# Level inverse on half the columns, queries by token, forget sums in fp32r halves, and a new plan of fill

## The diff under test

- Inverse: the products `tn` and `qn` move 32 of the 64 columns of each head and chunk, and the additions after them take half as many elements (strided). `y1` stays whole.
- Queries: the four tiles of queries were made with the weights as the stationary operand and 128 tokens moving; now the tokens are stationary and 512 query columns move, one accumulation, one copy by ScalarE, then four transposes by TensorE and one copy by VectorE.
- Forget sums: `logf` is written twice into a wide tile, so the sums come out at rows 0 to 7 and again at 32 to 39; ScalarE rounds all to fp32r, VectorE replaces the second set with the remainder. The product that adds them to the scores is now fp32r.
- The plan `BESIDE` is laid anew for all three engines. The file holds further definitions of `BESIDE` ahead of the one shown; the last one is in force. The lines of the old plan are left out.

```diff
...
+BESIDE = {
+    "pe": """0: f; 1: f_turn; 3: k.0.0 k.0.1 k.0.2; 5: k.0.3 k.1.0 k.1.1 k.1.2 k.1.3 k.2.0 k.2.1 k.2.2 k.2.3
+        k.3.0; 7: k.3.1 k.3.2 k.3.3; 9: q.0 q.1 q.2; 10: q.3; 11: q_turn; 13: v.0.0; 14: v.0.1 v.0.2 v.0.3
+        v.1.0; 16: v.1.1 v.1.2 v.1.3 v.2.0 v.2.1 v.2.2 v.2.3 v.3.0 v.3.1; 17: v.3.2 v.3.3; 20: forget_sums;
+        21: r.0; 22: r.1; 23: r.2; 24: r.3; 25: scores.0; 28: turn.0; 29: outputs.0; 30: scores.1; 34:
+        turn.1; 37: outputs.1 scores.2; 40: turn.2; 42: outputs.2; 44: scores.3; 46: turn.3; 48: outputs.3;
+        50: cache_sums; 52: stream_scores.0; 54: stream_turn.0; 55: stream_outputs.0; 57: stream_out_turn.0
+        stream_scores.1; 58: stream_turn.1; 61: stream_outputs.1 stream_out_turn.1""",
+    "act": """1: f_functions; 3: k.0; 6: split.7; 7: k.2 split.8; 9: split.9; 10: q; 13: split.10; 16: v.0 v.2;
+        17: split.11; 19: forget_sums split.12; 22: r.0 r.1 split.13; 23: r.2 r.3; 25: split.14; 26:
+        exponentials.0; 28: turned.0 kept.0; 32: exponentials.1; 34: turned.1; 37: kept.1 exponentials.2;
+        42: turned.2 kept.2; 44: exponentials.3; 47: turned.3 kept.3; 51: cache_sums; 53:
+        stream_exponentials.0 stream_turned.0; 54: split.15; 58: stream_exponentials.1 stream_turned.1; 61:
+        fox_hi; 64: split.16""",
+    "dve": """0: f_rows f_logits; 5: k.1 logf split.7; 7: k.3; 9: split.8; 11: split.9; 12: q; 13: split.10; 15:
+        v.1; 19: v.3 split.11; 20: forget_sums r.0; 21: split.12; 23: r.1 r.2; 24: r.3 masked.0; 27:
+        normalised.0; 28: split.13 turned.0; 33: masked.1 normalised.1; 35: split.14 turned.1; 37: masked.2;
+        39: normalised.2; 40: turned.2; 44: masked.3; 45: normalised.3; 46: turned.3; 53: stream_minimum.0
+        stream_inverse.0; 57: stream_scaled.0 stream_blend.0 stream_minimum.1 stream_inverse.1; 60:
+        split.15; 61: stream_scaled.1 stream_blend.1; 62: fox_lo; 64: split.16""",
 }
 
 
@@ -144,7 +192,7 @@
             point, names = entry.split(":")
             plan[engine][int(point)] = [(name.split(".")[0], *(int(n) for n in name.split(".")[1:]))
                                         for name in names.split()]
-    return plan, 66
+    return plan, 65
 
 
 PLAN, PLAN_END = plan_beside()
...
@@ -235,6 +283,8 @@
         with ExitStack() as early:
             early_hi, early_lo = (sb(f"early_{n}", [P, PANEL], F32R, early) for n in ("hi", "lo"))
         lora_wa, lora_g = eb("lora_wa", [P, FOXW]), eb("lora_g", [P, FOXW])
+        with ExitStack() as rows:
+            logf_wide = sb("logf_wide", [P, TT, SUM_ROWS], F32, rows)
         out_a, r_own = eb("out_a", [P, 256]), eb("r_own", [P, 4, P])
         t5, t6, t7, t8 = (eb(n, [P, TOK])[:, :] for n in ("t5", "t6", "t7", "t8"))
         ar = [eb("ar0", [P, 4, 1, P])]
@@ -244,8 +294,11 @@
         gK = eb("gK", [P, 8, P])
         state = [eb(f"state{i}", [P, 256]) for i in range(2)]
         q_own = eb("q_own", [P, 4, P])
-        c8 = eb("c8", [P, TOK])
+        with ExitStack() as rows:
+            c8 = sb("c8", [P, TOK], F32, rows)
+        sums = eb("sums", [P, TOK], F32R)
         fox = eb("fox", [P, 4, P])
+        q_tok = fox[:, :, :].rearrange("p j t -> p (j t)")
         q_blocks = eb("q_blocks", [P, NS, 4, 32])
         out2 = eb("out2", [P, P])
 
...
@@ -482,6 +536,8 @@
         pool.memset(gain_rows, 0.0).then_inc(s_gclear, 1)
         pool.memset(gain_factors, 1.0).then_inc(s_gclear, 1)
         pool.tensor_tensor(select[:, 0:16], ident[:, 0:16], ident[:, 32:48], ALU.add).then_inc(s_gsel, 1)
+        pool.wait_ge(s_mm, E0 + 2)
+        pool.memset(logf_wide[:, :, :], 0.0).then_inc(s_qb0, 1)
         pool.wait_ge(s_grow, GAIN_LOADS)
         pool.tensor_tensor(gain_rows, gain_rows, gain_factors, ALU.mult).then_inc(s_gprod, 1)
 
@@ -1080,23 +1136,28 @@
                 c = tile % 2
                 pe_columns(pe, K_PANEL + tile // 2, c, 0, K_USES + tile // 2, s_mm if c else s_pm, (quarter,))
             elif what == "q":
-                c = n[0] % 2
-                pe_columns(pe, Q_PANEL + n[0] // 2, c, OWN_AT, Q_USES + n[0] // 2, s_mm if c else s_pm)
+                pe_queries(pe, *n)
+            elif what == "q_turn":
+                pe.wait_ge(s_ev[0], 9)
+                pe.wait_ge(s_ev[1], 7)
+                for t in range(4):
+                    mm = pe.transpose(ps[:, 7, t * P:(t + 1) * P], q_tok[:, t * P:(t + 1) * P], ident[:, :])
+                mm.then_inc(s_qt, 1)
             elif what == "r":
                 c = n[0] % 2
                 if n[0] == 0:
                     pe.wait_ge(s_va, 2)
                 if n[0] == 1:
-                    pe.wait_ge(s_c8, 1)
+                    pe.wait_ge(s_c8, 2)
                 pe_columns(pe, R_PANEL + n[0] // 2, c, BEFORE_OWN, R_USES + n[0] // 2, s_mm if c else s_pm)
             elif what == "v":
                 pe_values(pe, *n)
             elif what == "forget_sums":
 
-                pe.wait_ge(s_logf, 1)
+                pe.wait_ge(s_lw, 2)
                 pe.wait_ge(s_vd, 2)
                 for t in range(TT):
-                    mm = pe.matmul(ps[0:FOXH, 7, t * P:TOK], logf[:, t, :], cst["tri_ones"][:, 0:TOK - t * P],
+                    mm = pe.matmul(ps[0:SUM_ROWS, 7, t * P:TOK], logf_wide[:, t, :], cst["tri_ones"][:, 0:TOK - t * P],
                                    start=(t == 0), stop=(t == OWN))
                 mm.then_inc(s_c, 1)
             elif what == "scores":
...
@@ -1128,13 +1189,18 @@
                 act.activation(f_tmp[:, :, :], f_tmp[:, :, :], ACT.Exp, scale=-1.0).then_inc(s_fa, 1)
                 act.wait_ge(s_fa, 2)
                 act.activation(f_tmp[:, :, :], f_tmp[:, :, :], ACT.Ln, bias=1.0).then_inc(s_fa, 1)
+            elif what == "forget_sums":
+                act.wait_ge(s_c, 1)
+                act.wait_ge(s_fmm, 2)
+                act.wait_ge(s_qb0, 2)
+                act.activation(sums[0:SUM_ROWS, :], ps[0:SUM_ROWS, 7, :], ACT.Copy).then_inc(s_c8, 1)
             elif what == "k":
                 wait_columns(act, K_PANEL + n[0] // 2, 0, K_USES + n[0] // 2)
                 act.wait_ge(s_ghl, 2)
                 act.activation(kT[:, n[0], :], ps[:, 6, :], ACT.Copy).then_inc(s_ev[0], 1)
             elif what == "q":
...
@@ -1171,7 +1237,6 @@
                 upto(E0 + n[0])
             elif what == "f_rows":
                 dve.wait_ge(s_fmm, 1)
-                dve.wait_ge(s_qb0, 2)
                 dve.tensor_copy(c8[0:FOXH, :], ps[0:FOXH, 6, :]).then_inc(s_frow, 1)
             elif what == "f_logits":
                 dve.wait_ge(s_fmm, 2)
@@ -1183,12 +1248,16 @@
                 dve.wait_ge(s_z, 1)
                 dve.scalar_tensor_tensor(out=logf[:, :, :], in0=logf[:, :, :], scalar=0.0, in1=f_tmp[:, :, :],
                                          op0=ALU.min, op1=ALU.subtract).then_inc(s_logf, 1)
+                dve.wait_ge(s_logf, 1)
+                dve.wait_ge(s_qb0, 3)
+                for at in (0, 32):
+                    dve.tensor_copy(logf_wide[:, :, at:at + FOXH], logf[:, :, :]).then_inc(s_lw, 1)
             elif what == "k":
                 wait_columns(dve, K_PANEL + n[0] // 2, 1, 0)
                 dve.tensor_copy(kT[:, n[0], :], ps[:, 7, :]).then_inc(s_ev[1], 1)
             elif what == "q":
-                wait_columns(dve, Q_PANEL + n[0] // 2, 1, 0)
-                dve.tensor_scalar(q_own[:, n[0], :], ps[:, 7, 0:P], Q_SCALE, None, ALU.mult).then_inc(s_ev[1], 1)
+                dve.wait_ge(s_qt, 1)
+                dve.tensor_copy(q_own[:, :, :], ps[:, 7, :].rearrange("p (j t) -> p j t", j=4)).then_inc(s_ev[1], 2)
             elif what == "v":
                 dve.wait_ge(s_mm, V_PANEL + 2) if n[0] == OWN else dve.wait_ge(s_vmm, n[0] + 1)
                 dve.tensor_copy(vtok[:, n[0], :], ps[:, 7, :]).then_inc(s_vd, 1)
@@ -1196,10 +1265,9 @@
                 c, m = n[0] % 2, n[0] // 2
                 dve_token_shift(dve, R_PANEL + m, n[0], c, R_USES + m, 5 + m)
             elif what == "forget_sums":
-                dve.wait_ge(s_c, 1)
-                dve.wait_ge(s_frow, 1)
-                dve.wait_ge(s_fmm, 2)
-                dve.tensor_copy(c8[0:FOXH, :], ps[0:FOXH, 7, :]).then_inc(s_c8, 1)
+                dve.wait_ge(s_c8, 1)
+                dve.tensor_tensor(sums[32:SUM_ROWS, :], ps[32:SUM_ROWS, 7, :], sums[32:SUM_ROWS, :].bitcast(F32),
+                                  ALU.subtract).then_inc(s_c8, 1)
             elif what == "masked":
                 dve_masked(dve, *n)
             elif what == "normalised":
@@ -1228,6 +1296,18 @@
                 dve.tensor_tensor(fox_lo[:, :, :], fox[:, :, :], fox_hi[:, :, :].bitcast(F32), ALU.subtract)\
                    .then_inc(s_mlo, 1)
 
+    def pe_queries(pe, quarter):
+
+        i = Q_PANEL + quarter // 2
+        if quarter % 2 == 0:
+            lo_ready(pe, i)
+        if quarter == 0:
+            pe.wait_ge(s_ev[0], 7)
+        for k in (2 * quarter, 2 * quarter + 1):
...
@@ -1252,14 +1332,16 @@
```

(89 more changed lines are left out.)

## The computation

```python
def fox_block(q, k, v, cq, ck, qpos, kpos):          # c is the running sum of log forget values
    s = jnp.einsum('bqhd,bkhd->bhqk', q, k).astype(jnp.float32) * (HEAD_DIM ** -0.5)
    bias = jnp.swapaxes(cq, 1, 2)[..., :, None] - jnp.swapaxes(ck, 1, 2)[..., None, :]
    mask = kpos[None, :] <= qpos[:, None]
    p = jax.nn.softmax(jnp.where(mask, s + bias, -jnp.inf), axis=-1)
    return jnp.einsum('bhqk,bkhd->bqhd', p.astype(v.dtype), v)

def rwkv7_scan(s0, r, w, k, v, a_, b_):
    def step(s, inp):
        r_t, w_t, k_t, v_t, a_t, b_t = inp
        sa = jnp.einsum('bhij,bhj->bhi', s, a_t)
        s = s * w_t[:, :, None, :] + sa[..., :, None] * b_t[:, :, None, :] + v_t[..., :, None] * k_t[:, :, None, :]
        return s, jnp.einsum('bhij,bhj->bhi', s, r_t)
...
proj = h @ w_in                                       # q, k, v, logf and the RWKV columns
```

## Baseline

| what | value |
|---|---|
| time, median of 2 runs | 1074.94 us (1071.48 to 1078.4) |
| the profiled execution's own time | 1072.39 us |
| its span, slowest core (core 6) | 1070.6 us |
| spans of the 8 cores | 1058.8 to 1070.6 us |
| TensorE busy | 1015.5 us, 95% |
| VectorE busy | 604.8 us, 56% |
| ScalarE busy | 509.5 us, 48% |
| GpSimd busy | 84.7 us, 8% |
| chain that ended last | PE 83%, DVE 7%, ACT 4%, issue 3%, DMA 2% |
| mean granted TensorE clock, core 6 | 0.984 of full speed |

### Its profile

One profiled execution on the slowest core, in us unless ns is written; L12 is line 12 of the kernel. 1 busy time (PEld: TensorE's weight loads), 2 busy tenths in 40 slices (PEclk: granted clock), 3 DMA queues, 4 the chain that ended last, 5 costly groups with the idle time before them and its releaser, 6 DMA issues.

```text
span 1070.6 us, 17513 instructions; the slowest of 8 cores (1058.8 to 1070.6 us)
## 1 busy us (share of the span) xinstructions
PE 1015.5 (95%) x7598; PEld 825.7 (77%) x7598; DVE 604.8 (56%) x651; ACT 509.5 (48%) x584; POOL 84.7 (8%) x98
## 2 busy tenths in 40 slices
PE   6999999999999989999998888899999999989997
PEld 5888888888888788679875666688878878768875
DVE  4333332323121365726365673489988988767885
ACT  5332322223121453643254533477777777666773
POOL 0000000000000121120131322010001000101000
PEclk9999999999999999999998999899999999999999
DMA  7323223232323243212224103469999999957993
GB/s 216 113 84 120 97 86 111 81 117 79 118 79 118 79 138 112 80 41 80 80 81 140 42 3 121 180 247 327 348 345 338 333 347 347 308 186 279 335 333 137
DMA packets 28091, 182.16 MB, mean 170 GB/s; under 512 B 4151, under 2 KB 4935, under 8 KB 6894
## 3 DMA queue, kind: packets, MB, share of 16 engines
q1 hardware_dynamic: 28014, 181.04, 49.2%
HBM read 179.17 MB, written 1.86 MB: 169 GB/s over the span
## 4 chain that ended last, share of the span: by engine, by line
PE 83%; DVE 7%; ACT 4%; issue 3%; DMA 2%; POOL 0%; SPq 0%; DVEq 0%; ACTq 0%
PE ps L443 67%; DVE w_lo L419 3%; DMA raw<-in_panels 2%; PE ps L1670 2%; PE ps L453 1%; ACT w_hi L405 1%; PE ps L1652 1%; PE ps L1262 1%; PE ps L1661 1%; PE ps L706 1%; PE ps L456 1%; PE ps L2230 1%; PE ps L1260 0%; PE ps L1301 0%; PE ps L582 0%
## 5 line engine op out<-in xcount | busy, mean ns | idle before, releaser
L419 DVE TENSOR_TENSOR w_lo<-raw,w_hi 128x2048 fp32r<-128x2048 f32 x85 | 194.4, 2293 | 124.3 <-ACT w_hi L405 124.2
L405 ACT ACTIVATE w_hi<-raw 128x2048 fp32r<-128x2048 f32 x86 | 164.1, 1914 | 197.6 <-PE ps L443 194.7
L443 PE MATMUL ps<-act_hi,w_hi 128*128 128x512 f32 (+3 forms) x536 | 199.1, 372 | 4.1 <-DVE act_lo L596 4.1
L443 PE MATMUL ps<-act_lo,w_hi 128*128 128x512 f32 (+3 forms) x536 | 196.6, 367 | 0.4 <-issue 0.4
L443 PE MATMUL ps<-act_hi,w_lo 128*128 128x512 f32 (+3 forms) x536 | 196.6, 367 | 0.0
L419 DVE TENSOR_TENSOR w_lo<-act_memory,w_hi 128x2048 fp32r<-128x2048 f32 x56 | 126.8, 2288 | 17.6 <-ACT w_hi L405 17.6
L443 PEld LDWEIGHTS ps<-act_hi,w_hi 128*128 128x128 f32 x536 | 102.5, 191 | 22.1 <-issue 5.2
L443 PEld LDWEIGHTS ps<-act_hi,w_lo 128*128 128x128 f32 x536 | 102.5, 191 | 16.8 <-issue 0.4
L443 PEld LDWEIGHTS ps<-act_lo,w_hi 128*128 128x128 f32 x536 | 102.6, 191 | 16.5 <-issue 0.7
L443 PE MATMUL ps<-w_hi,m_hi 128*128 128x512 f32 x272 | 110.0, 404 | 1.4 <-DVE w_lo L419 1.4
L405 ACT ACTIVATE w_hi<-act_memory 128x2048 fp32r<-128x2048 f32 x56 | 105.8, 1913 | 2.8 <-DMA act_memory<-in_panels 2.7
(11 more groups left out here) (342 smaller groups left out, 1483.3 us busy)
## 6 DMA issues: line engine op xcount, KB each, us to landing
raw<-in_panels SPq DMA_DIRECT2D x87, 1024.0 KB, 6.4
act_memory<-in_panels SPq DMA_DIRECT2D x56, 1024.0 KB, 10.5
x<-in_panels SPq DMA_DIRECT2D x18, 1024.0 KB, 10.2
x<-in_x SPq DMA_DIRECT2D x4, 512.0 KB, 8.9
k_cache<-in_k_cache SPq DMA_DIRECT2D x2, 1024.0 KB, 6.9
v_cache<-in_v_cache SPq DMA_DIRECT2D x2, 1024.0 KB, 7.9
consts<-in_consts SPq DMA_DIRECT2D x1, 928.0 KB, 7.9
g_post<-in_norm_g SPq DMA_DIRECT2D x1, 512.0 KB, 12.9
```

Of the source, the lines that this page charges most:

```text
L405: act.activation(hi[slot][:, :], raw_slots[raw_slot(i)], ACT.Copy).then_inc(s_hi, 1)
L419: dve.tensor_tensor(lo[slot][:, :], raw_slots[raw_slot(i)], hi[slot][:, :].bitcast(F32), ALU.subtract).then_inc(s_lo, 1)
L443: mm = pe.matmul(out, left[a], right[b], start=(first and n == 0), stop=(last and n == 2))
```

## Measured

The kernel now needs 1.0% less time.

| what | before | after |
|---|---|---|
| time, median | 1072.05 us (15 runs) | 1062.92 us (16 runs) |
| ratio, 95% interval | | 0.9899 [0.9870, 0.9927] |
| the profiled execution's own time | 1072.39 us | 1071.13 us |
| its span, slowest core | 1070.6 us (core 6) | 1069.3 us (core 0) |
| spans of the 8 cores | 1058.8 to 1070.6 us | 1050.0 to 1069.3 us |

A forecast was written before the change was run, and what follows sets the result against it. TensorE was taken to set the end through the mixer, so its saved time comes off nearly whole: 5.1 + 5.6 + 10.4 = 21 us, less some 3. 1074.9 - 18 gives 1057 us, range 1045 to 1069.

The forecast's parts named there:

- Queries: Mixer's four query tiles: 11.3 us falls to 5.7 plus about 0.5 of turning, 5.1 us less.
- Forget sums: Product adding forget sums to scores: four pairs fall from 1.91 us to 0.5 each in fp32r, 5.6 us less.
- Levels: Mixer's inverse: groups go by moving columns; `qn` saves 0.4 us each, 8 in all, `tn` 0.15 each, 2.4 in all.
- The rival that the prediction named: Short groups held by weight loads, new fill leaves waits on split weights: only some 5 us kept, ends at 1070.
- The deduction of 3 us: Some 3 us off for last-tile groups waiting on other engines and for fill covering waits less evenly.
- VectorE's additions: Additions after the inverse's products also shorten, which helps only in the last tile; no size given.

## Afterwards

### Why the prediction was right on the side and in the range, and wrong in its largest term

The change cut three things in the mixer of layer 0: the moving columns of `qn` and `tn`, the small fp32 products of the inverse (the levels); the instructions that make the queries; and the fp32 product that adds the forget sums to the scores. It also laid the fill between the groups anew. The prediction forecast 18 us less, 1057 us, in a range of 1045 to 1069. Measured were 1062.92 us, and by the ratio to the kernel before 10.8 us less.

**What bounds the kernel.** The prediction said that TensorE's products, back to back, set the end through the mixer, so that its time comes off nearly whole. That held for the two parts that did save TensorE time.

**Queries.** Said: 5.1 us less from 24 products of 512 moving columns in place of 96 of 128. With the old form put back alone the kernel's ratio to the one before went from 0.9899 to 0.9949, 5.4 us with an uncertainty of 3.6. Right.

**Forget sums.** Said: four pairs of fp32 products at 1.91 us fall to 0.5, 5.6 us in all. In the trace a pair takes 0.66 us; with fp32 put back alone the ratio is 0.9955, 6.0 us with an uncertainty of 3.5. Right.

**Levels: the step that failed.** Said: "such a group goes by its moving columns", so `qn` nearly halves and `tn` loses 0.15 us, 10.4 us in all. It was drawn from one pair of rows, gram products of 64 and of 128 moving columns at 0.47 and 0.88 us. They show that columns count from 64 upwards; they say nothing of what comes below, where the stationary 64 columns still have to be loaded for every matmul. Measured, a `qn` group takes 0.92 us on the chain with half the columns as with all, and the kernel with whole levels has the ratio 0.9891 [0.9871, 0.9910], no slower than with halved ones. With 32 moving and 64 stationary columns `qn` is busy 1.10 us, with 64 moving and 32 stationary 1.06, with 32 by 32 it is 0.69, against 1.10 for 64 by 64: loading and moving overlap, each as long as its own columns ask, and at 64 stationary columns the loading is already as long as the moving was. The trace of the kernel before had the hint: the weight loads of `tn` and `qn` (PEld) were busy for nearly as long as the matmuls, which took 0.69 and 1.10 us. The first line is `tn`, the second `qn`.

```profile
481.56 0.56 PEld L1661 LDWEIGHTS ps<-x 64*64 64x64 f32 x32 [0.35 <-issue]
482.02 1.02 PEld L1670 LDWEIGHTS ps<-x 64*64 64x64 f32 x32
```

`tn` shows the same pattern (0.69, 0.67, 0.65 and 0.46 us), but not all of its time is explained: it spreads its 32 instructions over four quadrants of the array, `qn` over two, and yet takes 0.62 us on the chain, where a group of gram products of the same size, also over four quadrants, takes 0.47. What adds the rest stays open.

By the Trainium skill, "TensorE: Matmul & The Clock Gate", section "LDWEIGHTS (loading the stationary operand)", a load takes the number of stationary columns divided by 1.2 in nanoseconds, whatever the rows: an estimate of 53 ns for 64 columns and 27 ns for 32. The traces come close: `qn` puts 16 loads into each of its two quadrants in 0.92 us, about 57 ns each, and with 32 by 32 columns the 16 start within 0.47 us (0.69 less the 0.22 of the last one), 31 ns apart. Both are about 4 ns above the estimate, and halving the columns takes off nearly half, as it says.

**The rival that the prediction named.** Its strongest way to a small gain was that weight loads hold the short groups and that waits on the split weights appear, so that some 5 us are kept and the kernel ends at 1070. The first half was the true cause. The price was not: the queries and the forget sums gave their 11 us all the same.

**The deduction of 3 us, for the last tile and for the plan.** No run shows a loss of that size. With the old plan of fill the ratio is 0.9919 [0.9889, 0.9949], not better than 0.9899; a loss of up to 2 us from the plan is not excluded. In the traces the lead of the fastest core falls from 11.0 us, when the streams' sums begin in the last tile, to 8.2 some 25 us later, and in the 80 us around this the granted clock is 0.91 against 0.98 before. In the mean of all eight cores the lead goes only from 8.3 to 7.9 us over the last tile. The mean clock of the eight cores from 580 to 700 us is 0.94 before and 0.90 after, in one profiled execution each. It is 0.96 in the kernel with whole levels, but also 0.96 in the one with the old plan, whose levels are halved, so halved groups need not lower it. Whether the changed kernel is granted less clock there as a rule was not measured and stays open.

**VectorE's additions.** They did shorten, 36 of them from 0.686 to 0.420 us, about 9.6 us of its time, and none of that is seen at the end: the kernel with the long additions and the full columns put back is as fast within 3.7 us.

**The main cause of the outcome.** The measured 10.8 us are the queries' 5.4 and the forget sums' 6.0, 11.4 in sum, within their uncertainties. Halving the columns of the inverse, which the forecast counted with 10.4 of its 21 us, gave nothing that could be measured (-0.9 us with an uncertainty of 3.7), because the loads of the 64 stationary columns hold those groups as long as the full columns did. That is why the gain was 1.0% and not the 1.7% forecast.

**Luck in the number.** A term of about half the sum came to nothing, and the time still lies in the range, because the range reached 12 us above the forecast and 3 us had been taken off for other reasons. The forecast also started from 1074.9 us, the median of two runs, where the median of 15 is 1072.05; from that it would have been 1054.

### What to carry to other kernels

A small fp32 matmul, as measured here, has two lengths, its moving and its stationary columns, and the longer one sets the pace of its quadrant; in fp32r, where the pair of forget-sums products took 0.66 us instead of 1.91, no such comparison was run. Before cutting one side, read what the other would leave, and choose the cut so that both shrink or so that the longer one does. A pair of rows that shows proportion above a size does not show it below. The same products with wide moving operands (5.4 us for 5.1 forecast), and fp32r halves in place of fp32 (6.0 for 5.6), gave what their rows promised, because the chain stood on TensorE at both places.

### What the runs showed of the hardware

- Loading and moving overlap: `qn`, busy per group, 1.10 us at 64 stationary by 64 moving columns, 1.10 at 64 by 32, 1.06 at 32 by 64 and 0.69 at 32 by 32.
- Matmuls in different quadrants start closer together than those in one quadrant: the 32 instructions of a `tn` group with 32 by 32 columns, over four quadrants, go in 0.28 us (483.92 to 484.20), 8.8 ns apart, where those of `qn` follow one another in one quadrant 31 ns apart.
- The order of quadrants may count: gram products of 64 by 64 columns take 0.47 us a group over four quadrants, `tn` and `y1`, which have the same size and visit them in another order, 0.62. No run changed the order alone.
- The chips of these runs granted different clocks to the same kernel: 0.984 to 0.993 on its cores in the profiled execution of 1072.39 us, 0.94 to 0.96 on most cores where its median was 1099.87 us, and 0.93 to 0.96 where it was 1104.72.
- The time of an unchanged stretch goes with the clock granted in it: from the streams' sums to the products behind the mixer one core took 58.7 us at 0.97 and another 65.6 at 0.82, in the same execution.
